# First expert's context rows multiplied during the latents' selection, with the zeroing and the second expert's loads moved behind the gathers

## The diff under test

- The first expert's context part (its gate, up and down) is taken out of `expert(0)` and is run ahead of it. VectorE does the context's two selection rounds after ten rounds of the latents' and makes `idx_c` at once; after two more latent rounds it turns the gathered context rows, and then does the last four.
- TensorE multiplies the context's units 0 to 5, then turns the latents' selection, then units 6 to 11. The filling matmuls are gone.
- The zeroing stands between the two gathers of the first expert; it was ahead of both.
- The second expert's loads wait until the first latent gather has landed, and every later load also for `e_lo`, as `raw` can now be released by the context part first.

```diff
@@ loads
                     sp.wait_ge(raw_used, 12 * e - 12 + u + 1)
+                    sp.wait_ge(e_lo_done, 12 * e - 12 + u + 1)
...
+            sp.wait_ge(got_l, 16)
             with sp.Fori(1, EXPERTS) as e:
@@ GpSimd
+            pool.wait_ge(h2_stored[0], 16 * 5)
+            pool.wait_ge(sel_read, 1)
+            gather_context(0)
+
             pool.wait_ge(zero_ready, 1)
             with pool.Fori(0, NT) as t:
                 plain(pool)
                 pool.dma_start(ffn_d[bass.ds(t * P, P), :], zero[:]).then_inc(ffn_zeroed, 16)
...
+            pool.wait_ge(sel_read, 4)
+            gather_latents(0)
+            pool.wait_ge(ffn_zeroed, 16 * NT + 16)
@@ TensorE
-            keep_busy(6, 9)
+            def first_context(u, bank, col, held):
+                pe.wait_ge(raw_in[u % 6], 16 * (u // 6 + 1))
+                context(u, bank, col, held)
+            pe.wait_ge(sel_ready, 1)
+            pe.transpose(ps[0:CAP_C, 3, 128:144], sel_v[0:EXPERTS, CAP_L:CAP], id16)
+            pe.transpose(ps[0:CAP_C, 3, 144:160], sel_f[0:EXPERTS, CAP_L:CAP], id16).then_inc(sel_turned, 1)
+            pe.wait_ge(flip_in, 16)
+            pe.wait_ge(sel_copied, 1)
+            pe.matmul(ps[:, 7, 0:2 * EXPERTS], flip[0:CAP_C, P:2 * P], sel_c[:], start=True, stop=True).then_inc(sel_flipped, 1)
+            pe.wait_ge(xc_turned, 1)
+            for u in range(4):
+                first_context(u, 4, 0, xc)
+            for u in range(4, 6):
+                first_context(u, 7, CAP_Q, xc)
+
+            pe.wait_ge(sel_ready, 2)
+            pe.transpose(ps[:, 2, 0:48], sel_v[:, 0:CAP_L], id48)
+            pe.transpose(ps[:, 2, 48:96], sel_f[:, 0:CAP_L], id48).then_inc(sel_turned, 1)
+            pe.wait_ge(sel_copied, 2)
+            pe.matmul(ps[:, 5, 0:2 * EXPERTS], flip[:, 0:P], halves[:, :, E2:E2 + EXPERTS], start=True, stop=True).then_inc(sel_flipped, 1)
+
+            for u in range(6, 8):
+                first_context(u, 7, CAP_Q, xc)
+            pe.wait_ge(sel_read, 3)
+            pe.wait_ge(hc_turned, 1)
+            for u in range(8, 12):
+                first_context(u, 7, 0, hcT)
             pe.wait_ge(sel_read, 5)
             turn_rows(0)
-            expert(0, False)
+            expert(0, False, first=True)
@@ ScalarE
             high(0, 3)
+            gate_context(0)
             high_rows(0)
-            expert(0, False)
+            act.wait_ge(ffn_zeroed, 16 * NT + 16)
+            expert(0, False, first=True)
@@ VectorE
-            select(*latents, range(10, 12))
             dve.wait_ge(aff_turned, 2)
             did(dve.tensor_copy(affT[0:EXPERTS, HALF:HALF + CTX], ps[0:EXPERTS, 3, 0:P]))
             select(slice(0, EXPERTS), affT[0:EXPERTS, HALF:HALF + CTX], CAP_L, range(CAP_C // 8), ends=True)
+            settle()
+            dve.tensor_copy(sel_f[0:EXPERTS, CAP_L:CAP], sel_i[0:EXPERTS, CAP_L:CAP]).then_inc(sel_ready, 1)
+            dve.wait_ge(sel_turned, 1)
+            dve.tensor_copy(sel_c[:], ps[0:CAP_C, 3, 128:160]).then_inc(sel_copied, 1)
+            dve.wait_ge(sel_flipped, 1)
+            did(dve.tensor_scalar(row_f[:], ps[:, 7, EXPERTS:2 * EXPERTS], 4.0, flip[:, 2 * P:2 * P + 1], ALU.mult, ALU.add))
+            settle()
+            dve.tensor_copy(idx_c[:], row_f[:]).then_inc(sel_read, 1)
+            dve.tensor_copy(val_c[:], ps[:, 7, 0:EXPERTS]).then_inc(sel_read, 1)
...
+            select(*latents, range(10, 12))
+            turn_context(0)
             select(*latents, range(12, CAP_L // 8), ends=True)
@@ VectorE, first expert
-            for q in range(3):
-                low(0, q)
+            low(0, 0)
+            hidden_context(0, 1)
+            low(0, 1)
+            low(0, 2)
             low_rows(0)
-            turn_context(0)
             low(0, 3)
-            expert(0, False)
+            expert(0, False, first=True)
```

More of the change, by code:

```diff
@@ L792, in _, with gather_latents, gather_context @@
             pool.memset(zero[:], 0.0).then_inc(zero_ready, 1)
+            def gather_latents(e):
+                if e:
+                    pool.wait_ge(xg_turned, 2 * e)
+                pool.indirect_dma_start(xg_l[:], None, h2_d, bass.IndirectOffsetOnAxis(ap=idx_l[:, e:e + 1], axis=0))\
+                    .then_inc(got_l, 16)
+            def gather_context(e):
+                if e:
+                    pool.wait_ge(xc_turned, e)
+                pool.indirect_dma_start(xg_c[:], None, h2_q, bass.IndirectOffsetOnAxis(ap=idx_c[:, e:e + 1], axis=0))\
+                    .then_inc(got_c, 16)
+            pool.wait_ge(h2_stored[0], 16 * 5)
+            pool.wait_ge(sel_read, 1)
+            gather_context(0)
             pool.wait_ge(zero_ready, 1)
@@ L797, in _ @@
             pool.dma_start(ffn_d[TOK:TOK + P // 4, :], zero[0:P // 4, :]).then_inc(ffn_zeroed, 16)
-            pool.wait_ge(ffn_zeroed, 16 * NT + 16)
             for b in range(2):
@@ L801, in _ @@
                 pool.wait_ge(h2_stored[b], 16 * (5 - b))
[L803 to L817, removed]
+            pool.wait_ge(sel_read, 4)
+            gather_latents(0)
+            pool.wait_ge(ffn_zeroed, 16 * NT + 16)
             for e in range(EXPERTS):
                 if e + 1 < EXPERTS:
-                    gather(e + 1)
+                    gather_latents(e + 1)
+                    gather_context(e + 1)
                 pool.wait_ge(out_ready, 2 * e + 1)
@@ L1131, in _ @@
             pe.transpose(ps[0:EXPERTS, 3, 0:P], aff[:, 0, 0, :], ident).then_inc(aff_turned, 1)
[L1133 to L1145, removed]
             def turn_rows(e):
@@ L1183, in context, with expert @@
                 mm.then_inc(raw_used, 1)
-            def expert(e, last):
+            def expert(e, last, first=False):
                 for u in range(4):
@@ L1191, in expert @@
                     latent(e, u, 2, x_hi, x_lo)
[L1193 to L1199, removed]
+                if not first:
+                    pe.wait_ge(xc_turned, e + 1)
+                    for u in range(4):
+                        context(u, 4, 0, xc)
+                    pe.wait_ge(out_ready, 2 * e)
+                    for u in range(4, 8):
+                        context(u, 7, CAP_Q, xc)
                 for half in range(2):
-                    pe.wait_ge(hid_done, 3 * e + half + 1)
+                    pe.wait_ge(hid_done, 3 * e + half + (2 if first else 1))
                     for k in range(4 * half, 4 * half + 4):
@@ L1210, in expert @@
                     latent(e, u, 5, hT_hi, hT_lo, hT_lo_done)
-                pe.wait_ge(hc_turned, e + 1)
-                for u in range(8, 12):
-                    context(u, 7, 0, hcT)
-            keep_busy(6, 9)
+                if not first:
+                    pe.wait_ge(hc_turned, e + 1)
+                    for u in range(8, 12):
+                        context(u, 7, 0, hcT)
+            id16, id48 = ident[0:EXPERTS, 0:EXPERTS], ident[0:E2 + EXPERTS, 0:E2 + EXPERTS]
+            def first_context(u, bank, col, held):
[8 more added lines that the diff above has]
+            pe.wait_ge(xc_turned, 1)
+            for u in range(4):
+                first_context(u, 4, 0, xc)
[10 more added lines that the diff above has]
+            pe.wait_ge(hc_turned, 1)
+            for u in range(8, 12):
+                first_context(u, 7, 0, hcT)
             pe.wait_ge(sel_read, 5)
             turn_rows(0)
-            expert(0, False)
+            expert(0, False, first=True)
             with pe.Fori(1, EXPERTS - 1) as e:
@@ L1539, in high_rows, with gate_context, expert @@
                     act.copy(x_hi[:, 4 * half:4 * half + 4, :].rearrange("p k n -> p (k n)"), ps[:, 2 + half, :]).then_inc(x_hi_done, 1)
-            def expert(e, last):
+            def gate_context(e):
+                act.wait_ge(raw_used, 12 * e + 4)
+                if not isinstance(e, int) or e:
+                    act.wait_ge(hid_done, 3 * e)
+                act.activation(sg_c[:], ps[:, 4, 0:CAP_Q], ACT.Silu).then_inc(sg_done, 1)
+            def expert(e, last, first=False):
                 for u in range(4, 8):
@@ L1549, in expert @@
                     high(e, u)
-                act.wait_ge(raw_used, 12 * e + 4)
-                act.wait_ge(hid_done, 3 * e)
-                act.activation(sg_c[:], ps[:, 4, 0:CAP_Q], ACT.Silu).then_inc(sg_done, 1)
+                if not first:
+                    gate_context(e)
                 for half in range(2):
@@ L2081, in _, with turn_context @@
             select(slice(0, EXPERTS), affT[0:EXPERTS, HALF:HALF + CTX], CAP_L, range(CAP_C // 8), ends=True)
+            settle()
[7 more added lines that the diff above has]
+            dve.tensor_copy(val_c[:], ps[:, 7, 0:EXPERTS]).then_inc(sel_read, 1)
+            dve.tensor_scalar(row_c[:], row_f[:], flip[:, 2 * P + 1:2 * P + 2], flip[:, 2 * P + 2:2 * P + 3], ALU.mult, ALU.add)\
+               .then_inc(sel_read, 1)
+            def turn_context(e):
+                dve.wait_ge(got_c, 16 * (e + 1))
```

(20 more changed lines are left out.)

## The program it belongs to

```python
def expert_choice_ffn(h, w_router, w_gate, w_up, w_down):   # called once for the context, once for the latents
    cap = EC_CAPACITY_FACTOR * t // N_EXPERTS                # 16 context rows, 128 latent rows
    aff = jax.nn.softmax((hf @ w_router).astype(jnp.float32), axis=-1)
    vals, idx = lax.top_k(aff.T, cap)
    xs = hf[idx]
    hid = jax.nn.silu(jnp.einsum('ecd,edf->ecf', xs, w_gate)) * jnp.einsum('ecd,edf->ecf', xs, w_up)
    out = jnp.einsum('ecf,efd->ecd', hid, w_down) * vals[..., None].astype(h.dtype)
    y = jnp.zeros_like(hf).at[idx.reshape(-1)].add(out.reshape(-1, d))
```

## The kernel as it stood

| what | value |
|---|---|
| time, median of 3 runs | 2111.87 us (2110.12 to 2112.75) |
| the profiled execution's own time | 2111.6 us |
| its span in the trace | 2109.8 us |
| TensorE busy in the span | 1998.3 us, 95% |
| VectorE busy | 1184.1 us, 56% |
| ScalarE busy | 743.8 us, 35% |
| GpSimd busy | 238.1 us, 11% |
| share of TensorE in the chain that ended last | 91% |

### Its profile

How to read it: one execution, slowest core, us unless ns; L and a number is a source line. 1 busy time by engine, 2 the same in 40 slices (tenths; PEclk the granted TensorE clock), 3 DMA queues, 4 the chain that set the end, 5 groups by cost and what they waited for, 6 DMA issues and landing times.

```text
span 2109.8 us, 32708 instructions
## 1 busy us (share of the span) xinstructions
PE 1998.3 (95%) x12739; PEld 1729.6 (82%) x12739; DVE 1184.1 (56%) x1622; ACT 743.8 (35%) x840; POOL 238.1 (11%) x243
## 2 busy tenths in 40 slices
PE   5999999999999999999999996699999999999992
PEld 3798989888999999999999885577777777777772
DVE  4654545465554232232112656877777767777765
ACT  6622121221111111111111332455556555556552
POOL 1010101000000000000000113211121111121102
PEclk9999999999999999999999997799999999999997
DMA  9111112214444111112323748388888788888768
GB/s 312 37 51 46 42 43 73 79 41 143 138 140 128 43 38 50 40 40 67 95 90 115 270 148 308 112 321 321 321 308 310 263 309 320 320 312 317 265 252 311
DMA packets 179574, 365.97 MB, mean 173 GB/s; under 512 B 10564, under 2 KB 99596, under 8 KB 178628
## 3 DMA queue, kind: packets, MB, share of 16 engines
q1 hardware_dynamic: 162736, 311.23, 40.6%
q0 software_dynamic: 16688, 54.06, 8.4%
q10 hardware_dynamic: 100, 0.03, 0.0%
HBM read 322.26 MB, written 43.02 MB: 173 GB/s over the span
## 4 chain that ended last, share of the span: by engine, by line
PE 91%; DVE 4%; DMA 3%; SPq 1%; ACT 1%; issue 1%; DVEq 0%; ACTq 0%
PE ps L900 11%; PE ps L902 11%; PE ps L901 11%; PE ps L1163 8%; PE ps L1165 8%; PE ps L1172 8%; PE ps L1181 8%; PE ps L922 3%; PE ps L923 3%; PE ps L924 3%; PE ps L971 2%; PE ps L973 2%; PE ps L972 2%; PE ps L1081 2%; PE ps L1083 1%; PE ps L1082 1%
## 5 line engine op out<-in xcount | busy, mean ns | idle before, releaser
L2057 DVE TENSOR_TENSOR e_lo<-raw,e_hi 128x2048 fp32r<-128x2048 f32 x192 | 439.4, 2290 | 92.7 <-ACT e_hi L1533 92.7
L1533 ACT CAST e_hi<-raw 128x2048 fp32r<-128x2048 f32 x192 | 367.2, 1914 | 213.4 <-PE ps L1172 213.4
L900 PE MATMUL ps<-h_hi,w_hi 128*128 128x384 f32 x960 | 323.0, 336 | 1.9 <-DVE w_lo L1641 1.9
L901 PE MATMUL ps<-h_lo,w_hi 128*128 128x384 f32 x960 | 321.8, 335 | 0.0
L902 PE MATMUL ps<-h_hi,w_lo 128*128 128x384 f32 x960 | 321.8, 335 | 0.0
L1641 DVE TENSOR_TENSOR w_lo<-w_raw,w_hi 128x1024 fp32r<-128x1024 f32 x64 | 78.0, 1220 | 213.0 <-ACT w_hi L1278 212.9
L900 PEld LDWEIGHTS ps<-h_hi,w_hi 128*128 128x128 f32 x960 | 181.1, 189 | 8.9 <-issue 6.1
L901 PEld LDWEIGHTS ps<-h_lo,w_hi 128*128 128x128 f32 x960 | 181.2, 189 | 0.0
L902 PEld LDWEIGHTS ps<-h_hi,w_lo 128*128 128x128 f32 x960 | 181.0, 189 | 0.0
L1163 PE MATMUL ps<-e_hi,x_hi 128*128 128x512 f32 x512 | 159.6, 393 | 0.2 <-ACT x_hi L1539 0.2
L1165 PE MATMUL ps<-e_lo,x_hi 128*128 128x512 f32 x512 | 157.7, 389 | 0.0
(11 more groups left out here) (278 smaller groups left out, 3262.3 us busy)
## 6 DMA issues: line engine op xcount, KB each, us to landing
raw<-in_w_gate_dram SPq DMA_DIRECT2D x64, 1024.0 KB, 8.3
raw<-in_w_up_dram SPq DMA_DIRECT2D x64, 1024.0 KB, 13.5
raw<-in_w_down_dram SPq DMA_DIRECT2D x64, 1024.0 KB, 12.7
w_raw<-in_w_in_dram SPq DMA_DIRECT2D x48, 512.0 KB, 4.0
ada_k<-in_w_ada_dram SPq DMA_DIRECT2D x64, 256.0 KB, 2.7
merged_d<-merged POOLq DMA_DIRECT2D x16, 576.0 KB, 3.5
ada<-in_w_ada_dram SPq DMA_DIRECT2D x7, 1024.0 KB, 17.5
ret_part<-merged_d POOLq DMA_DIRECT2D x8, 576.0 KB, 4.0
```

The source lines that it names most:

```text
L900: pe.matmul(out, w_hi[:, slot, k, :], xh, start=(k == 0), stop=False)
L901: pe.matmul(out, w_hi[:, slot, k, :], xl, start=False, stop=False)
L1533: act.copy(e_hi[u % 4][:].rearrange("p k n -> p (k n)"), raw[(u + 8) % 12][:].rearrange("p k n -> p (k n)"))\
L2057: dve.tensor_tensor(e_lo[u % 4][:].rearrange("p k n -> p (k n)"), raw[(u + 8) % 12][:].rearrange("p k n -> p (k n)"), e_hi[u % 4][:].rearr ...
```

## Forecast, written ahead of the run

VectorE's selection sets the pace until 1338.55 us, then the latent gather and TensorE's first expert. About 7.7 us gained, less 3.5 for the later gather, leaves 4.2; less 0.7 for the clock gives 3.5 less: 2108.4 us, range 2105.0 to 2112.5.

## Timing with the edit

The kernel needs nearly the same time, 0.2% less.

The changed kernel takes 2109.95 us, median of 20 runs (2105.77 to 2112.11), against 2113.65 us for the kernel before in the same 20 rounds (2110.12 to 2117.11): 3.7 us less, a ratio of 0.998 with a 95% interval of 0.9974 to 0.9987. The profiled execution's span is 2106.5 us, 3.3 less than before. TensorE's busy time is nearly the same (1998.7 us, 1998.3 before).

A forecast was written before the change was run, and what follows sets the result against it.

The forecast's parts named there:

- the wait for the hidden rows would come open: Expert 0: without the context matmuls TensorE waits about 2.7 us for hidden rows, some 0.2 more for the second half.
- about 7.7 us of expert 0 would be gained: Expert 0: 10.6 us of context matmuls leave, waits for the hidden rows take part back, leaving about 7.7 us gained.
- the latent gather would start about 3.5 us later: Selection: the 2.77 us round trip made twice, plus affinity wait and row turning (0.4 us each), less what leaves the end.
- the zeroing's stores would have drained: At the later latent gather: the stores of the zeroing should have drained by then; no size given.
- the second expert's earlier loads cost nothing: Second expert: its loads start earlier and cost nothing.
- the clock would cost 0.7 us, and up to 3: Last four context units and first latent ones: may run partly at 1.2 GHz; 0.7 us taken, up to 3.
- the slow way: Six context units at half speed (10.6 us) delay the latents' turning 2 to 3 us, last four 7.2 us; about 2114 us.

## Review

### Why the prediction was right in sum, and where its terms were off

The prediction of 3.5 us less, 2108.4 us, has the direction and the size: measured were 3.7 us less. (The kernel before had a median of 2113.65 us in the compared rounds, 1.8 us above the one that the prediction started from, and the changed kernel 2109.95, 1.6 above the forecast.) The main cause is that 10.6 us of context matmuls left the first expert and ran while TensorE waited for the selection and for the gather of the latent rows. With these matmuls put back, and the rest of the change kept, the kernel took 2116.21 us: 2 us more than the kernel before (ratio 1.001, interval 1.0 to 1.0019), and not 3.7 less.

Part of the agreement is luck: three terms were off by 0.5, 1.5 and 2.5 us and nearly cancel, the last against the first two. Of the 10.63 us, 2.94 were left in the traces when the second expert began (93.45 us after the selection's first copy, 96.39 before). The rest went as follows; "first latent" is the first matmul of the first expert on latent rows, counted from that copy, and "expert 0" the time from there to the second expert:

| term | us |
|---|---|
| context matmuls out of expert 0 (7.04 + 3.59) | -10.63 |
| longer selection, rows gathered later (first latent after 52.99 us in the execution whose last four context units ran at 2.4 GHz, 50.94 before) | +2.05 |
| last four context units at 1.2 GHz (54.59 - 52.99) | +1.60 |
| TensorE's wait for the hidden rows in expert 0 | +2.27 |
| clock at 1.2 GHz behind that wait (38.86 - 37.25; the second is expert 0 of a kernel with the same wait and no fall) | +1.61 |
| rest: the second half of the hidden rows (their turning took 1.25 us in the kernel without the fall, 1.09 before) | +0.16 |
| sum | -2.94 |

With the matmuls put back first latent came after 53.26 us, 2.32 later than before; the clock was at 1.2 GHz there on the way to the row numbers, which took 0.35 us longer than in the changed kernel. So the two ways to the price of the longer selection agree within 0.1 us.

Point by point:
- **That the wait for the hidden rows would come open, at about 2.7 us, and that about 7.7 us of expert 0 would be gained.** The mechanism was right and the wait was 2.27 us. VectorE was at the 2.29 us remainder of unit 10 when the up units ended; with that remainder put behind the hidden rows the wait was 0.79 us. Without the fall of the clock expert 0 gains 45.45 - 37.25 = 8.2 us, 0.5 more than forecast; with it 6.6.
- **That the latent gather would start about 3.5 us later.** It started 2.23 us later. The step charged the full 2.77 us of the old round trip to the middle of the rounds. Measured were 2.07 us for the context's trip, and the last trip, from `sel_f` to `idx_l`, shrank from 2.60 to 1.96 us, as it holds the latents alone and TensorE's clock was already up (with the clock at 1.2 GHz it took 2.31). The gather was 0.3 us shorter besides, and first latent came 2.05 us later and not 3.5, leaving out the slowed units.
- **That the zeroing's stores would have drained, and the second expert's earlier loads cost nothing.** Both held: DMA moved 18 GB/s from 1340 to 1342 us, the gather took 5.9 us from issue to landing where the chain of the kernel before has 6.24, and the loads start at 1346.41 us, not 1369.58, with no wait of TensorE traced to them.
- **That the clock would cost 0.7 us, and up to 3.** This is the term that was mis-sized. The profiled execution lost 1.6 us ahead of the first rows and 1.6 in expert 0, 3.2 in all: 2.5 more than the 0.7, and a little past the 3. The prediction placed the fall at the four last units and the first latent ones; it didn't name the one behind the wait in expert 0, which was there in three executions of three. The four units took 5.35, 5.33 and 3.66 us in these; at full speed they take 3.59. With filling matmuls in both places the clock stayed at 2.4 GHz, and the stretch up to expert 1 took 90.62 us and not 93.45. (The six fillers ahead of the four units took 2.79 us for a hole of 2.23, so 0.6 us of them stood in the way.) The later gather and expert 0, charged 1.5 and 0.5 us too much, made up for most of the clock.
- **That the slow way, with the six context units holding up the latents' selection, would end at 2114 us.** It didn't occur: the clock rose on the way (0.61 in the stretch from 1332 to 1334 us, 1.00 in the next), so the six units took 7.68 us, and TensorE then idled 0.81 us until the latents' selection was ready to turn, in two more executions 1.43 and 1.57 us. The last four units were slowed, but to 5.35 us and not 7.2.

### What to carry to other kernels

Work that moves into an engine's idle time leaves open the waits that it had covered. Look up, in the old trace, what each neighbour was doing under it: here the remainder of unit 10, which VectorE took ahead of the hidden rows. With it behind them, expert 0 took 35.77 us and not 38.86, 3.1 us less, as much as the whole change brought in the traces (2.94). The timed medians, 2107.43 and 2109.95 us, point the same way, but their intervals overlap. Where a moved piece comes in parts, count the holes between them as well as the parts: a hole of about 2 us cost up to 1.6 us more through the clock. Filling matmuls in such holes are worth trying, but no longer than the hole; here, with both holes filled, the kernel took 2107.75 us, with an interval that still overlaps that of the changed kernel.

### What the runs showed of the hardware

- TensorE's clock fell without a long stretch of idleness. In the changed kernel its largest single wait since the clock had last risen was 2.23 us in one place and 2.27 in the other, and in the profiled execution the granted clock fell from 1.00 to 0.50 some 1.3 and 1.0 us after the engine had begun to work again. In another execution it fell at about 1375.5 us, some 0.2 us before the second wait was over; and there the first fall came at about 1341.3 us, with no wait longer than 1.43 us ahead of it. It is the work behind the hole that is slowed. With a wait of 0.79 us in the second place the clock stayed at 1.00 there, and with one of 2.27 it did so once, in a kernel with filling matmuls further ahead.
- The same program gets the fall at different moments. Ahead of the first rows the context's last four units took 5.35, 5.33 and 3.66 us in three executions. The Trainium skill, "TensorE: Matmul & The Clock Gate", Part 1, calls the number of slow matmuls at a start "run-variable". No run here shows a start; these executions show such a variation for a fall in the middle of a kernel.
- Small operations of TensorE follow its clock in a chain of waits: the latents' trip from `sel_f` to `idx_l` took 1.96 us with the clock at 1.00 in the changed kernel, and 2.31 us (1339.75 to 1342.06) with it at 0.50 in the kernel that has the rest of the change but the context matmuls back in the first expert, with the same instructions.
